# Constant-tile products of TensorE at the three residual normalisations of a two-layer diffusion step: left out

## The chip, the core and the metric

One NeuronCore of a Trainium2 chip runs the whole program. The metric is the device time of one execution in microseconds (us). TensorE (PE) multiplies, VectorE (DVE) and ScalarE (ACT) do elementwise work, GpSimd (POOL) helps them, and SyncE (SP) issues most of the transfers.

## What is computed

Two groups of 128 tokens (context tokens and latent tokens, 1024 channels) go through two layers. Each layer is an input projection, a short convolution and a differential attention side by side, a gated merge and an output projection; then a channel mixer, which is a dense SwiGLU in layer 0 and eight experts of which each token takes two in layer 1. After each of the two halves of a layer stands a residual with a layer norm, and what follows reads the result through a modulation by shift and scale:

```python
xp = layer_norm(ALPHA * xp + mp[2] * m_p, ln1_g[l], ln1_b[l])
hp = modulate(xp, mp[3], mp[4])          # x * (1 + scale) + shift
f_p = swiglu(hp, ...)                    # layer 0; moe_swiglu in layer 1
xp = layer_norm(ALPHA * xp + mp[5] * f_p, ln2_g[l], ln2_b[l])
```

The same lines run for the latent tokens (xs). All of it is in 32-bit floats.

## The kernel before

**Products.** Each weight matrix is cut into tiles of up to 512 columns by 128 rows of contraction. To keep the accuracy of 32-bit floats, each operand is split into a high part (`w_hi`, `xT_hi`) and a rest (`w_lo`, `xT_lo`), and `mm3` (L1308 to L1312) multiplies high by high, rest by high and high by rest, so three products per tile. The weights come through a ring of three slots in SBUF (`raw`); ACT writes `w_hi` (L568), DVE or POOL writes `w_lo` (L846, L466), and PE multiplies. Order on each engine is that of the program text; semaphores join the engines.

**A residual normalisation.** There are three places where the output of one half is normalised and handed to the next product inside the program: behind the token mixer of layer 0 (n = 0), behind the dense mixer of layer 0 (n = 1), and behind the token mixer of layer 1 (n = 2). They are called stop 1, stop 2 and stop 3 here. The fourth, behind the experts, ends the program and has no product behind it. At each stop the groups g = 0 and g = 1 follow each other: `rows_by_group` finishes the last weight tile for g = 0 first, so that DVE can add the residual of g = 0 and take its statistics while PE multiplies for g = 1. Then, for each group, ACT takes the root (L572), DVE turns it into a scale (L857, L858), ACT writes the normalised rows `xhat` (L579), PE transposes them in eight 128 by 128 pieces (`transpose_xhat`, L1381), ACT and DVE apply shift and scale (L586, L875), ACT writes `xT_hi` (L591) and DVE writes `xT_lo` (L881), whose semaphore `mod_ok` lets PE go on.

**What PE does behind the transposes.** At stops 1 and 2 comes `first_block` (L1320). It multiplies all of g = 0 first, in two halves of 12 products of 512 columns; between the halves stand the transposes of g = 1 (L1326). Then it waits for `mod_ok` of g = 1 and does 24 products for that. At stop 3 the transposes of g = 1 follow those of g = 0 directly in PE's program, and the router's 24 products (L1679 to L1681) come once both groups are modulated; the plan of the experts is then made on DVE, rows are scattered and gathered by DMA, and the passes over the experts begin with `gather` (L1448).

**The constant tiles.** `r_hi` and `r_lo` hold the router's weights, which don't change in an execution. `idle_products(n)` multiplies pieces of them n times into `bank[2]`, whose content nobody reads. At each stop it runs with n = 8 ahead of the transposes of g = 0 and with n = 16 behind them: 72 products in all, at stops 1 and 3 behind a wait for `r_parts`.

Of the kernel before, what the change touches and what calls it, by code (L numbers as in the profile page):

```python
# [12 lines left out]
P = 128  # L13
# [14 lines left out]
COL = 512  # L28
# [13 lines left out]
CHUNKS = len(DOWN)  # L42
PER_EXPERT = 2 * CHUNKS + len(DOWN)
JOBS = HEADS * G
IDLE_BEFORE, IDLE_BEHIND = 8, 16


PASSES = NE + 3
# [9 lines left out]
def program(nc, a, out):  # L58
    with ExitStack() as ctx:
        def sb(name, shape, dt=F32):  # L60
            return ctx.enter_context(nc.sbuf_tensor(name, shape, dt))

        def sem(name):
            return ctx.enter_context(nc.semaphore(name))
# [39 lines left out]
        r_hi = sb("r_hi", [P, KD, 66], F32R)  # L104
        r_lo = sb("r_lo", [P, KD, 66], F32R)
# [15 lines left out]
        bank = [ctx.enter_context(nc.psum_tensor(f"bank{i}", [P, COL], F32)) for i in range(8)]  # L121
# [57 lines left out]
        def head(b0, j):  # L179
# [45 lines left out]
        r_zero, r_parts, r_mm, r_row, r_col, r_max, r_exp = (  # L225
            sem(n) for n in ("r_zero", "r_parts", "r_mm", "r_row", "r_col", "r_max", "r_exp"))
# [27 lines left out]
        def half_at(l, tick):  # L254
            if not PARTS < tick < 9 * PARTS:
                return None
            if l == 0:
                return None if tick % PARTS == 0 else 2 * QUAD * quads(l)[0] + tick // PARTS * 3 - 3 + tick % PARTS - 1
            return None if tick % 2 == 0 else 2 * QUAD * quads(l)[0] + (tick - PARTS) // 2
# [5 lines left out]
        def quad_turned(l, tick):  # L265
            if tick % 2 == 1:
                return None
            return quad_done(l, tick - 2) if quad_done(l, tick - 2) is not None else quad_done(l, tick - 3)

        stream = [("ada", n // 2, n % 2) for n in range(2 * QUAD)]  # L270
        for l in range(DEPTH):
            needed = [(PARTS * (r - 1) + 2 * half + 1, 0, ("weights", turn0[l] * SLOTS + r, half))
                      for r in range(Q_LAYER * SLOTS) for half in range(2)]
            for tick in range(TICKS):
                n = half_at(l, tick)
                if n is not None:
                    needed.append((tick, 1, ("ada", n // 2, n % 2)))
            stream += [entry for _, _, entry in sorted(needed)]
            if l == 0:
                stream += [("weights", d, half) for d in range(Q_LAYER * SLOTS, turn0[1] * SLOTS) for half in range(2)]  # L280
# [548 lines left out]
        def _(dve):  # L829
# [242 lines left out]
            def rotate_sums(b):  # L1072
                x1, x2, t4, _, _ = rotated(b)
                V.tensor_tensor(x1, t4[0], t4[1], ALU.subtract)
                then(V.tensor_tensor(x2, t4[2], t4[3], ALU.add))
# [231 lines left out]
        def _(pe):  # L1307
# [73 lines left out]
            def transpose_xhat(n, g):  # L1381
                pe.wait_ge(xhat_ok, G * n + g + 1)
                for k in range(KD):
                    ins = pe.transpose(bank[4 * g + k // 4][:, (k % 4) * T:(k % 4 + 1) * T],
                                       xhat[:, g, k * P:(k + 1) * P], ident[:, :])
                ins.then_inc(xhat_t, 1)

            idle_hi, idle_lo = (w[:, :, :].rearrange("p k e -> p (k e)") for w in (r_hi, r_lo))

            def idle_products(n):  # L1390
                for i in range(n):
                    pe.matmul(bank[2][:, :], idle_lo[:, 0:P], idle_hi[:, 0:COL], start=i == 0, stop=i == n - 1)

            def gates_turned(l):

                pe.wait_ge(ada_kept, (4, 6)[l])
                for i in range(2):
                    for g in range(G):
                        ins = pe.matmul(bank[0][0:KD, (G * i + g) * P:(G * i + g + 1) * P], adaT[:, l, 2 + 3 * i, :, g], ident[:, :],
                                        start=True, stop=True)  # L1400
                ins.then_inc(gate_t, 1)
# [124 lines left out]
            for l in range(DEPTH):  # L1526
                q0 = turn0[l]
                if l:
                    idle_products(IDLE_BEFORE)
                    transpose_xhat(2 * l, 0)  # L1530
                    idle_products(IDLE_BEHIND)

                def conv_transposes(c):

# [54 lines left out]
                for pos in range(IN_BLOCKS):  # L1589
                    n = IN_BLOCKS * l + pos  # L1590
# [7 lines left out]
                    for unit in range(PARTS):  # L1598
# [7 lines left out]
                        if quad_turned(l, tick) is not None:  # L1606
                            i = quad_turned(l, tick)
# [54 lines left out]
                pe.wait_ge(m_ok, 4 * l + 4)  # L1662
                rows_by_group(q0 + 1, 2, xT_hi, xT_lo, 4, 8)
                q0 += 2
                pe.wait_ge(r_parts, 2)
                idle_products(IDLE_BEFORE)
                transpose_xhat(2 * l + 1, 0)
                idle_products(IDLE_BEHIND)
                if l:
                    transpose_xhat(2 * l + 1, 1)  # L1670
                if l == 0:
# [2 lines left out]
                else:  # L1674
# [9 lines left out]
                    for g in range(G):  # L1684
                        ins = pe.matmul(bank[3][:, g * NE:(g + 1) * NE], logits[:, g * T:(g + 1) * T], ident[0:NE, 0:NE],
                                        start=True, stop=True)
# [9 lines left out]
                    for i, terms in enumerate((((before, 0),), ((all_ones, 0), (before, 1)), ((all_ones, 0), (all_ones, 1)))):  # L1696
                        for t, (m, g) in enumerate(terms):
                            ins = pe.matmul(bank[2][:, 64 + i * NE:64 + (i + 1) * NE], m[:, :], one_hot[:, g, :],
                                            start=t == 0, stop=t == len(terms) - 1)
# [43 lines left out]
```

## Time and profile before

| | |
|---|---|
| median of 3 runs | 1231.74 us (1231.68 to 1233.32) |
| the profiled execution, its own time | 1232.15 us |
| its span, first to last instruction | 1230.3 us |
| mean granted clock of TensorE | 0.967 of full speed |
| busy, share of the span | PE 92%, DVE 69%, ACT 57%, POOL 11% |
| stop 1, stop 2, stop 3 in the trace | from 304.3, from 501.6, from 760.8 us |

The span is the stretch of the trace; the time is what the device reports for the same execution, 1.85 us more. A share of busy time is a mean over the whole program, so what a stop costs is read from its own stretch. The granted clock is 1.0 at 2.4 GHz and 0.5 at 1.2 GHz.

### The profile page before, as it was taken

The page shows a single profiled execution, that of the slowest core. Times are in us where ns is not written, and L with a number is a line of the kernel's source. Part 1 is how long each engine was busy: PE and PEld are TensorE (multiplying, and loading weights), DVE is VectorE, ACT ScalarE, POOL GpSimd, SP SyncE. Part 2 cuts the span into 40 slices and gives each one's busy share as a digit, 9 for nine tenths or more (in the row PEclk, how much of TensorE's full clock was granted, in tenths as well). Part 3 has the DMA queues.
Part 4 walks back from the last instruction along what each step waited for, and adds up shares of the span by engine and source line. Part 5 has one row for each costly group of instructions (what it writes and reads, how often), then busy time and mean ns, then how long its engine had stood idle before and what let it go on. Part 6 is the DMA issues. An engine that isn't in the chain of part 4 may idle for free.

```text
span 1230.3 us, 15641 instructions
## 1 busy us (share of the span) xinstructions
PE 1129.3 (92%) x5533; PEld 892.6 (73%) x5533; DVE 852.8 (69%) x1203; ACT 707.1 (57%) x1008; POOL 133.7 (11%) x142
## 2 busy tenths in 40 slices
PE   5699999999999999899999999379999999999980
PEld 1466667887788888766667887368878888888870
DVE  1575657767575455696657676358889889889965
ACT  1444545644644444544545645268888888888862
POOL 5040000001170000440000002220000000000001
PEclk9799999999999999999999999689999999999995
DMA  9799997665469656488775664179999999999952
GB/s 328 278 365 330 318 322 254 203 186 197 140 213 411 222 178 196 132 273 299 261 264 202 215 206 162 57 270 376 375 376 385 377 379 383 379 378 385 376 198 101
DMA packets 167064, 336.78 MB, mean 274 GB/s; under 512 B 6704, under 2 KB 27296, under 8 KB 167008
## 3 DMA queue, kind: packets, MB, share of 16 engines
q1 hardware_dynamic: 158288, 307.78, 71.0%
q0 software_dynamic: 8688, 28.25, 6.7%
q8 instruction: 35, 0.57, 0.2%
q14 instruction: 21, 0.17, 0.0%
q10 hardware_dynamic: 32, 0.01, 0.0%
HBM read 318.68 MB, written 17.33 MB: 273 GB/s over the span
## 4 chain that ended last, share of the span: by engine, by line
PE 84%; ACT 5%; DVE 5%; DMA 3%; issue 2%; POOL 0%; ACTq 0%; SPq 0%; DVEq 0%; POOLq 0%
PE bank L1310 24%; PE bank L1312 24%; PE bank L1311 24%; PE bank L1504 4%; ACT w_hi L568 2%; DMA raw<-in_ada_w 1%; PE bank L1567 1%; PE bank L1585 1%; DVE xT_lo L881 1%; PE bank L1459 1%; PE bank L1575 1%; ACT work L586 1%; DVE w_lo L846 1%; ACT xT_hi L591 1%; PE bank L1448 1%
## 5 line engine op out<-in xcount | busy, mean ns | idle before, releaser
L846 DVE TENSOR_TENSOR w_lo<-raw,w_hi 128x1024 fp32r<-128x1024 f32 (+1 forms) x492 | 571.3, 1190 | 191.7 <-ACT w_hi L568 189.6
L568 ACT ACTIVATE w_hi<-raw 128x1024 fp32r<-128x1024 f32 (+1 forms) x504 | 500.8, 1008 | 314.6 <-PE bank L1312 314.5
L1310 PE MATMUL bank<-w_hi,xT_hi 128*128 128x512 f32 (+1 forms) x1056 | 414.5, 392 | 18.4 <-DVE w_lo L846 12.3
L1312 PE MATMUL bank<-w_lo,xT_hi 128*128 128x512 f32 (+1 forms) x1056 | 403.1, 382 | 0.0
L1311 PE MATMUL bank<-w_hi,xT_lo 128*128 128x512 f32 (+1 forms) x1056 | 402.4, 381 | 0.0
L1310 PEld LDWEIGHTS bank<-w_hi,xT_hi 128*128 128x128 f32 x1056 | 200.4, 190 | 62.4 <-issue 14.2
L1312 PEld LDWEIGHTS bank<-w_lo,xT_hi 128*128 128x128 f32 x1056 | 199.1, 189 | 35.8
L1311 PEld LDWEIGHTS bank<-w_hi,xT_lo 128*128 128x128 f32 x1056 | 199.7, 189 | 31.1
L1310 PE MATMUL bank<-w_hi,hT_hi 128*128 128x512 f32 x360 | 141.8, 394 | 0.0
L1312 PE MATMUL bank<-w_lo,hT_hi 128*128 128x512 f32 x360 | 140.5, 390 | 0.0
L1311 PE MATMUL bank<-w_hi,hT_lo 128*128 128x512 f32 x360 | 140.3, 390 | 0.0
L1312 PEld LDWEIGHTS bank<-w_lo,hT_hi 128*128 128x128 f32 x360 | 67.6, 188 | 14.3
L1310 PEld LDWEIGHTS bank<-w_hi,hT_hi 128*128 128x128 f32 x360 | 67.6, 188 | 13.6 <-issue 0.4
L1311 PEld LDWEIGHTS bank<-w_hi,hT_lo 128*128 128x128 f32 x360 | 67.6, 188 | 13.4
L1504 PE MATMUL bank<-raw,cond_st 128*32 128x512 f32 x384 | 56.1, 662 | 9.4 <-DMA raw<-in_ada_w 8.9
L723 ACT ACTIVATE qkT<-bank 128x256 f32<-128x256 f32 (+1 forms) x32 | 14.0, 438 | 73.7 <-PE bank L1557 41.5
L466 POOL TENSOR_TENSOR w_lo<-raw,w_hi 128x1024 fp32r<-128x1024 f32 x12 | 29.8, 2496 | 175.7 <-ACT w_hi L568 175.7
L539 POOL DMA_INDIRECT work<-y_rows,row_no x4 | 3.9, 966 | 388.9 <-DMA y_rows<-work 387.9
L1201 DVE TENSOR_SCALAR work<-bank,rsum 128x128 f32<-128x128 f32 x32 | 11.2, 351 | 45.9 <-PE bank L1585 45.9
L731 ACT ACTIVATE work<-bank,nmx 128x128 f32<-128x128 f32 (+1 forms) x64 | 26.4, 418 | 16.8 <-DVE nmx L1184 16.4
L1504 PEld LDWEIGHTS bank<-raw,cond_st 128*32 128x32 f32 x384 | 8.0, 112 | 32.3 <-DMA raw<-in_ada_w 18.1
L1182 DVE TENSOR_REDUCE mx<-bank 128x1 f32<-128x128 f32 (+1 forms) x64 | 19.9, 353 | 14.7 <-PE bank L1567 13.4
(236 smaller groups left out, 864.9 us busy)
## 6 DMA issues: line engine op xcount, KB each, us to landing
raw<-in_w_in SPq DMA_DIRECT2D x52, 1024.0 KB, 7.4
raw<-in_ada_w SPq DMA_DIRECT2D x48, 1024.0 KB, 7.5
raw<-in_moe_w_gate SPq DMA_DIRECT2D x32, 1024.0 KB, 7.4
raw<-in_moe_w_up SPq DMA_DIRECT2D x32, 1024.0 KB, 8.0
raw<-in_moe_w_down SPq DMA_DIRECT2D x32, 1024.0 KB, 7.8
raw<-in_moe_w_gate SPq DMA_DIRECT2D x16, 768.0 KB, 8.9
raw<-in_moe_w_up SPq DMA_DIRECT2D x16, 768.0 KB, 7.5
raw<-in_moe_w_down SPq DMA_DIRECT2D x16, 768.0 KB, 7.8
```

The source lines that it names most:

```text
L466: pool.tensor_tensor(w_lo[:, unit, 0:n], raw[:, r, at:at + n], w_hi[:, unit, 0:n].bitcast(F32), ALU.subtract)\
L568: nc.scalar.activation(w_hi[:, unit, 0:n], raw[:, r, at:at + n], ACT.Copy).then_inc(hi_done, 1)
L586: ins = nc.scalar.activation(modulated[:, g, k, :], bank[4 * g][:, k * T:(k + 1) * T], ACT.Identity, bias=modB[:, n, k, g:g + 1], scale=mo ...
L591: nc.scalar.activation(xT_hi[:, :, g, :], modulated[:, g, :, :], ACT.Copy).then_inc(mod_hi, 1)
L723: nc.scalar.activation(qkT[:, j % 2, 0:n], bank[QK][:, 0:n], ACT.Copy).then_inc(j_qkT, 1)
L731: ins = nc.scalar.activation(e_buf[:, j % 2, i, 0:n], scores(i)[:, 0:n], ACT.Exp, bias=nmx[:, j % 2, i:i + 1], scale=SCALE, accum_out=esum ...
L846: V.tensor_tensor(w_lo[:, unit, 0:n], raw[:, r, at:at + n], w_hi[:, unit, 0:n].bitcast(F32), ALU.subtract).then_inc(lo_done, 1)
L1182: ins = V.tensor_reduce(mx[:, y, i:i + 1], scores(i)[:, 0:n], AX_X, ALU.max)
L1310: pe.matmul(o, hi, wh, start=start, stop=False)
L1311: pe.matmul(o, lo, wh, start=False, stop=False)
L1312: return pe.matmul(o, hi, wl, start=False, stop=stop)
L1504: ins = pe.matmul(bank[ADA][32 * j:32 * j + 32, :], cond_st[:, 4 * half + j, at:at + 32], raw[:, r, c0:c0 + COL], start=v == 0 and half == ...
```

## The change

The 72 products on constant tiles are taken out, with the wait for `r_parts` ahead of them at stops 1 and 3. The router's own wait for `r_parts` (L1675) stays. Nothing is put in their place and nothing else is edited: where they stood, PE has no instruction and waits for the next semaphore.

```diff
-IDLE_BEFORE, IDLE_BEHIND = 8, 16
...
-            idle_hi, idle_lo = (w[:, :, :].rearrange("p k e -> p (k e)") for w in (r_hi, r_lo))
-
-            def idle_products(n):
-                for i in range(n):
-                    pe.matmul(bank[2][:, :], idle_lo[:, 0:P], idle_hi[:, 0:COL], start=i == 0, stop=i == n - 1)
-
...
                 if l:
-                    idle_products(IDLE_BEFORE)
                     transpose_xhat(2 * l, 0)
-                    idle_products(IDLE_BEHIND)
...
                 rows_by_group(q0 + 1, 2, xT_hi, xT_lo, 4, 8)
                 q0 += 2
-                pe.wait_ge(r_parts, 2)
-                idle_products(IDLE_BEFORE)
                 transpose_xhat(2 * l + 1, 0)
-                idle_products(IDLE_BEHIND)
                 if l:
                     transpose_xhat(2 * l + 1, 1)
```

On PE's own program at stop 3, before the change: the last products of the output projection, the constant tiles (L1392), the transposes (L1384) and the router's first products.

```order
L1312 MATMUL bank<-w_lo,xT_hi 128x512
L1392 MATMUL bank<-r_hi,r_lo 128x512 x8
L1384 MATMUL bank<-ident,work 128x128 x8
L1392 MATMUL bank<-r_hi,r_lo 128x512 x16
L1384 MATMUL bank<-ident,work 128x128 x8
L1679 MATMUL bank<-xT_hi,r_hi 66x256
```

The same place in the changed kernel, whose lines have moved up by 1 (12 for the router's):

```order
L1311 MATMUL bank<-w_lo,xT_hi 128x512
L1383 MATMUL bank<-ident,work 128x128 x16
L1667 MATMUL bank<-xT_hi,r_hi 66x256
L1668 MATMUL bank<-xT_hi,r_lo 66x256
L1669 MATMUL bank<-xT_lo,r_hi 66x256
```

The transposes of the two groups, 8 and 8, now stand side by side, each still behind its own wait for `xhat_ok`; no other instruction of any engine changes its place.

## Rows read from the trace of the kernel before

**Rows 1.** The page: the chain that ended last by engine; granted clock in 40 slices.

```profile
PE 84%; ACT 5%; DVE 5%; DMA 3%; issue 2%; POOL 0%; ACTq 0%; SPq 0%; DVEq 0%; POOLq 0%
...
PEclk9799999999999999999999999689999999999995
```

**Rows 2.** Timeline of PE at stop 1: start, us, operation, count, idle before it.

```profile
304.31 2.02 PE L1392 MATMUL bank<-r_hi,r_lo 128*128 128x512 f32 x8
307.79 1.09 PE L1384 MATMUL bank<-ident,work 128*128 128x128 f32 x8 [1.46 <-ACT work L579]
308.63 3.98 PE L1392 MATMUL bank<-r_hi,r_lo 128*128 128x512 f32 x16
312.89 0.50 PE L1310 MATMUL bank<-w_hi,xT_hi 128*128 128x512 f32 x1 [0.28 <-DVE xT_lo L881]
...
316.44 1.09 PE L1384 MATMUL bank<-ident,work 128*128 128x128 f32 x8 [0.52 <-ACT work L579]
...
321.48 0.50 PE L1310 MATMUL bank<-w_hi,xT_hi 128*128 128x512 f32 x1 [1.20 <-DVE xT_lo L881]
```

**Rows 3.** Timeline of PE at stop 2.

```profile
501.64 2.02 PE L1392 MATMUL bank<-r_hi,r_lo 128*128 128x512 f32 x8
504.15 1.09 PE L1384 MATMUL bank<-ident,work 128*128 128x128 f32 x8 [0.49 <-ACT work L579]
...
510.33 0.47 PE L1310 MATMUL bank<-w_hi,xT_hi 128*128 128x512 f32 x1 [1.35 <-DVE xT_lo L881]
...
513.64 1.09 PE L1384 MATMUL bank<-ident,work 128*128 128x128 f32 x8 [0.35 <-ACT work L579]
```

**Rows 4.** Timeline of PE at stop 3 and in the routing behind it.

```profile
760.84 2.02 PE L1392 MATMUL bank<-r_hi,r_lo 128*128 128x512 f32 x8
764.32 1.09 PE L1384 MATMUL bank<-ident,work 128*128 128x128 f32 x8 [1.46 <-ACT work L579]
...
772.91 1.09 PE L1384 MATMUL bank<-ident,work 128*128 128x128 f32 x8 [3.76 <-ACT work L579]
778.04 0.45 PE L1679 MATMUL bank<-xT_hi,r_hi 128*66 128x256 f32 x1 [4.04 <-DVE xT_lo L881]
...
787.62 0.58 PE L1698 MATMUL bank<-one_hot,before 128*128 128x8 f32 x2 [2.30 <-DVEq L966]
```

**Rows 5.** Windows of 1 us: length, busy (count) of five engines, granted clock, DMA, GB/s.

```profile
50.00:51.00 1.00, 1.00 (x5) 0.77 (x5) 0.00 (x0) 0.00 (x0) 0.00 (x0) 0.80 1.01 383
774.00:775.00 1.00, 0.00 (x1) 0.00 (x0) 0.96 (x3) 0.96 (x3) 0.00 (x0) 0.51 0.00 0
780.00:781.00 1.00, 1.00 (x7) 1.00 (x7) 0.00 (x0) 0.00 (x0) 0.00 (x0) 0.58 0.00 0
787.00:788.00 1.00, 0.38 (x2) 0.38 (x3) 0.75 (x5) 0.00 (x0) 0.00 (x0) 0.84 0.00 0
811.00:812.00 1.00, 1.00 (x4) 0.75 (x4) 0.00 (x0) 0.63 (x1) 0.00 (x0) 0.72 1.03 391
```

**Rows 6.** Timeline of PE: first product of the program's first block.

```profile
45.35 0.77 PE L1310 MATMUL bank<-w_hi,xT_hi 128*128 128x512 f32 x1 [9.83 <-DVE w_lo L846]
```

**Rows 7.** Timeline of PE: the first gather and the first expert product.

```profile
804.43 1.97 PE L1448 MATMUL bank<-ident,work 128*128 128x128 f32 x8 [14.51 <-DMA work<-x_rows]
...
808.41 0.80 PE L1310 MATMUL bank<-w_hi,xT_hi 128*128 128x512 f32 x1 [2.01 <-DVE xT_lo L1014]
```

**Rows 8.** The chain in order of time (start, us): a product at either clock.

```profile
322.45 0.23 PE bank L1310
...
810.06 0.43 PE bank L1310
```

**Rows 9.** All waits of PE from 519 to 760 us: in total, times, longest.

```profile
PE bank L1310 <- DVE xT_lo L881: 1.2, 1, 1.2
```

**Rows 10.** Timeline of DVE at stop 3: the rests of g = 0 and g = 1.

```profile
768.14 1.23 DVE L881 TENSOR_TENSOR xT_lo<-work,xT_hi 128x1024 fp32r<-128x1024 f32 x1 [1.25 <-ACT xT_hi L591]
...
776.67 1.23 DVE L881 TENSOR_TENSOR xT_lo<-work,xT_hi 128x1024 fp32r<-128x1024 f32 x1 [1.26 <-ACT xT_hi L591]
```

## The prediction, made before the changed kernel ran

> **What bounds the kernel now.** I read the chain that ended last first, because it says whose time is the kernel's time: 84% of it is PE [rows 1]. Then the row of granted clocks on the page: it is near full speed everywhere but at the start, in one slice past the middle and at the end [rows 1]. So outside those places PE works at 2.4 GHz and without a break. Third, the timeline of PE at the three stops [rows 2 to 4]. The reader is to see there that PE is not what the stops wait for. The transposes of g = 0 start when ACT has written the normalised rows (1.46, 0.49 and 1.46 us of idle time after the 8 constant products), and the next real product starts when DVE has written `xT_lo` (0.28 and 1.35 us after the 16 constant products at stops 1 and 2). The constant products lie wholly inside waits, with at least 0.28 us to spare. Last, the waits of PE behind a stop: from 519 to 760 us there is one wait of 1.2 us, the one for g = 1 in `first_block`, and no other [rows 9]. A delay of PE in `first_block` is therefore never caught up: it goes to the end one for one.
>
> **What the removal saves.** Nothing directly. All 72 products are in front of waits that end later than they do, so the transposes and the first products start when they did. Nor do the other engines gain by a quiet PE: the same DVE operation took 1.23 us at 768.14, mostly under constant products, and 1.23 us at 776.67 with PE stopped [rows 10]. The wait for `r_parts` was satisfied long before. I cost all of that at 0, with DVE, ACT and their semaphores as the cover.
>
> **What the removal uncovers: the clock.** The change leaves PE without products for longer. Counting about 0.15 us for the last product to run out (my reading of the spacing of products), stop 1 becomes: nothing from 304.46 to 307.79 (3.33 us), transposes of 1.09 us, nothing from 308.88 to 312.89 (4.01 us) [rows 2]. Stop 2: 501.79 to 504.15 (2.36 us), transposes, then 505.24 to 510.33 (5.09 us) [rows 3]. Stop 3: 760.99 to 764.32 (3.33 us), transposes, then 765.41 to 772.91 (7.50 us), transposes, and 4.04 us as now [rows 4].
>
> The trace has two places to compare. At stop 3 the last constant product ends at 772.91 - 3.76 = 769.15; PE does nothing but 8 transposes from then on, and the 1 us window that starts at 774.00 has a clock of 0.51, so the clock fell at 774.0, 4.9 us after the last product and right behind the transposes [rows 4, 5]. After the router PE stopped at 787.62 - 2.30 = 785.32 and the window at 787 has 0.84: x us at 1.0 and the rest at 0.5 give x = 0.68, a fall at 787.68, only 2.4 us after PE stopped [rows 4, 5]. Against this, none of the stretches that hold constant products shows a low clock in the slices of stops 1 and 2 [rows 1]. Without products for 8.4, 8.5 and 11.9 us but for 1.09 us of transposes, all three stops are longer than the 4.9 us in which the clock fell. I take it that it falls in each.
>
> The Trainium skill (TensorE: Matmul & The Clock Gate, Part 4: PE-mode transpose) says that transposes don't count as PE activity in the same way as products. By that rule stop 1 is one quiet stretch, and this trace agrees: the clock fell at 774.0 in spite of 8 transposes in the 4.9 us ahead. Were they to count in full, the sum below would shrink to the rival "no fall".
>
> **How long it stays low.** Three times in the trace PE resumes at 0.5, and the clock rises: work from 45.35, rise at 50.40 (0.80 in the window at 50); from 778.04, rise at 780.84 (0.58); from 808.41, rise at 811.56 (0.72) [rows 4 to 7]. That is 5.05, 2.80 and 3.15 us, mean 3.67. The spread is not explained by the work, so I treat it as a draw between 2.8 and 5.05.
>
> **The sum.** A product on the path takes 0.23 us at the high and 0.43 us at the low clock [rows 8], so of each us at the low clock 1 - 0.23/0.43 = 0.465 us is lost; 3.67 us lose 1.71 us.
> 1. Stop 1, first half of `first_block`: its 12 products end 0.52 us before the transposes of g = 1 may start [rows 2], so 1.71 - 0.52 = 1.19 us reach those transposes, and through modulation the whole of g = 1. From the end of these transposes to the first product of g = 1 DVE and ACT need 3.95 us; the second half of g = 0, 12 products, fits in it (2.8 us) once the clock is up. Bounds: 2.80 and 5.05 us low give 0.78 and 1.83.
> 2. Stop 2, the same with 0.35 us to spare [rows 3]: 1.36 us. Bounds 0.95 and 2.00.
> 3. Transposes of g = 0 met by a low clock. Eight take 1.97 us low and 1.09 us high: 0.88 more [rows 2, 7], all on the path. They start 3.33, 2.36 and 3.33 us after the last product. The falls seen came 2.4 and 4.9 us after; between these I choose chances of 0.4, 0.1 and 0.4: 0.9 x 0.88 = 0.79 us. Bounds 0 and 2.64.
> 4. Stop 3, transposes of g = 1: surely low in the changed kernel, 7.5 us into a quiet stretch. They were at the high clock in this execution, but the fall came right behind them, so before they will be low in about every second execution; the difference to a median is 0.44 us. Bounds 0 and 0.88.
> 5. The router, the first gather and the first expert products meet the low clock already. Their rises are in the 3.67 us mean, so I add 0.
>
> Sum: 1.19 + 1.36 + 0.79 + 0.44 = 3.78 us. The profiled execution took 1232.15 us, 1.85 us more than its span of 1230.3. That is 0.41 us above the median of the three runs, and since the rises and falls are drawn anew in each execution, I compare medians: 1232.15 + 3.78 - 0.41 = 1235.5 us, 0.31% slower.
>
> The Trainium skill (TensorE: Matmul & The Clock Gate, HAM oscillation) prices a low clock at half of the time that it lasts. By that rule 3.67 us would cost 1.84 us, each of the first two terms would be 0.13 us larger and the result 1235.8 us. I go by the row, 0.465, as the price per product is measured here.
>
> **The rivals.**
> - *The clock low at all three stops* (above), chance 0.70, time 1235.5, own range 1233.4 to 1237.5.
> - *No fall at stops 1 and 2.* If the transposes count as activity, the quiet pieces are 3.3 and 4.0 us, or 2.4 and 5.1. For it: the one fall inside a stop of this trace came 4.9 us after the last product, and no piece of these stops alone is longer than 5.1 us. Against it: the fall after only 2.4 us, right behind 16 transposes. Then only terms 3 and 4 of stop 3 are left, 0.35 + 0.44, or nothing: 1231.7 to 1232.5. Chance 0.14.
> - *The low clock lasts through the first half and the transposes of g = 1.* Then 12 products lose 12 x 0.20 = 2.4 us, the transposes 0.88, less 0.5: 2.8 us at each block, 5.6 + 0.79 + 0.44 = 6.8, so 1238.5. For it: one rise took 5.05 us, and 12 low products last 5.16. Against: the two others took about 3. Chance 0.13.
> - *Faster: the 16 constant products sometimes hold up the first product.* At stop 1 they end just 0.28 us before it [rows 2]. If the clock were low inside a stop already, 16 of them would take 16 x 0.43 = 6.9 instead of 3.98 us and delay `first_block` by 2.9 - 0.28 = 2.6 us. It decides if the median execution of before has that: then removing them gives about 1231.7 - 2.6 = 1229.1. Against it: the profiled execution shows full clock there, and the three times lie within 1.64 us. Chance 0.03.
>
> **How the numbers follow.** 1235.5 is the likeliest case's. About 0.2%, 2.5 us, is what a measurement of this kernel can tell from no change, so "slower" starts at 1234.2. Of the 0.70 some 0.09 ends below that, since two early rises and high-clock transposes give 1.73 + 0 + 0.4 = 2.1 us. Slower: 0.61 + 0.13 = 0.74. Same: 0.14 + 0.09 = 0.23. Faster: 0.03. The range for 8 in 10 runs from 1233.0, which leaves out "no fall", to 1237.8, which takes in the likely case with its late rises and leaves out most of the late-rise rival.
>
> **What the profile after should show.** The granted clock 0.5 from somewhere in 307 to 310 us to about 317, again near 507 to 514, and from about 765 instead of 774. The first products at stops 1 and 2 at 0.63 us long as at the program's start, 0.43 apart, and their transposes of g = 1 1.2 to 1.4 us later than 3.55 and 3.31 us after the first product. Transposes of g = 1 at stop 3 of about 1.97 us. No new wait anywhere else, and ACT, DVE and POOL rows with the same durations. I am wrong if the page's clock row keeps its nines at stops 1 and 2, or if PE finds time to catch up behind the block.

## The result and the profile after

The changed kernel took 1234.88 us (median of 20 runs, 1232.52 to 1237.10), the kernel before 1231.74 us (median of 20, 1230.81 to 1235.56). The medians lie 3.14 us apart; the ratio is 1.0021 with a 95% interval of 1.0014 to 1.0028, so the change costs 1.7 to 3.4 us. That is slower, as forecast, and near the lower edge of what the forecast called slower (from 1234.2 us); the interval reaches below that edge, but not to zero.

The profiled execution of the changed kernel took 1233.77 us with a span of 1232.0 us; it lies 1.1 us below the median of its 20. The clock row of its page answers to the one in [rows 1]:

```profile
PEclk7799999999899999899999999679999999999995
```

Two slices that were nines before are eights now, the one with stop 1 and the one with stop 2. (The slice with the first gather goes from 8 to 7: the rise there is at 813.3 instead of 811.56. The sevens at the start differ between the executions of kernels with the same code there.) The timeline of PE at the three stops, with the columns of [rows 2 to 4]:

```profile
306.18 1.09 PE L1383 MATMUL bank<-ident,work 128*128 128x128 f32 x8 [3.28 <-ACT work L578]
311.28 0.79 PE L1309 MATMUL bank<-w_hi,xT_hi 128*128 128x512 f32 x1 [4.00 <-DVE xT_lo L880]
311.87 0.63 PE L1310 MATMUL bank<-w_hi,xT_lo 128*128 128x512 f32 x1
312.30 0.63 PE L1311 MATMUL bank<-w_lo,xT_hi 128*128 128x512 f32 x1
...
315.58 0.39 PE L1311 MATMUL bank<-w_lo,xT_hi 128*128 128x512 f32 x1
315.82 1.03 PE L1383 MATMUL bank<-ident,work 128*128 128x128 f32 x8
...
320.80 0.50 PE L1309 MATMUL bank<-w_hi,xT_hi 128*128 128x512 f32 x1 [1.22 <-DVE xT_lo L880]
...
503.47 1.09 PE L1383 MATMUL bank<-ident,work 128*128 128x128 f32 x8 [2.34 <-ACT work L578]
509.60 0.77 PE L1309 MATMUL bank<-w_hi,xT_hi 128*128 128x512 f32 x1 [5.03 <-DVE xT_lo L880]
...
518.94 0.50 PE L1309 MATMUL bank<-w_hi,xT_hi 128*128 128x512 f32 x1 [1.21 <-DVE xT_lo L880]
...
764.52 1.11 PE L1383 MATMUL bank<-ident,work 128*128 128x128 f32 x8 [3.28 <-ACT work L578]
773.13 1.97 PE L1383 MATMUL bank<-ident,work 128*128 128x128 f32 x8 [7.50 <-ACT work L578]
779.14 0.45 PE L1667 MATMUL bank<-xT_hi,r_hi 128*66 128x256 f32 x1 [4.04 <-DVE xT_lo L880]
```

The quiet pieces have the lengths worked out ahead (3.3 and 4.0, 2.3 and 5.0, 3.3 and 7.5 us). The first block of stop 1 begins with products 0.43 us apart. Its transposes of g = 1 now follow the first half without a gap, where there were 0.52 us before, and start 4.54 us after the first product instead of 3.55 [rows 2]. At stop 3 the transposes of g = 1 take 1.97 instead of 1.09 us [rows 4]. Windows of 1 us around the falls and rises (length, busy of PE, PEld, DVE, ACT, POOL, granted clock, DMA share, GB/s):

```profile
308.00:309.00 1.00, 0.00 (x0) 0.00 (x0) 0.75 (x3) 0.97 (x4) 1.00 (x1) 0.54 1.04 408
314.00:315.00 1.00, 1.00 (x4) 0.80 (x3) 0.00 (x0) 0.74 (x1) 0.00 (x0) 0.55 0.31 41
506.00:507.00 1.00, 0.00 (x0) 0.00 (x0) 0.93 (x3) 0.17 (x1) 1.00 (x1) 0.53 0.79 254
512.00:513.00 1.00, 1.00 (x4) 0.80 (x3) 0.00 (x0) 0.86 (x1) 1.00 (x3) 0.56 0.66 49
765.00:766.00 1.00, 0.63 (x6) 0.38 (x4) 0.31 (x2) 0.69 (x2) 0.50 (x1) 0.73 0.00 0
```

A fall in a window whose mean clock is c lies (c - 0.5)/0.5 of a us into it, a rise (1 - c)/0.5. The clock was at 1.2 GHz from 308.1 to 314.9, from 506.1 to 512.9, and from 765.5 on. It rose 3.6 and 3.3 us after the first product of the blocks. Behind the blocks nothing is caught up: from the first product of g = 1 at stop 1 to the transposes of stop 2 both traces take 182.67 us.

One measure is used for the kernels in the table: the length of a stop in the trace, from the start of the transposes of g = 0 to the first product of g = 1 (stops 1 and 2) or of the router (stop 3). It holds nothing of the rest of the program.

| profiled execution | stop 1 | stop 2 | stop 3 |
|---|---|---|---|
| before | 13.69 | 14.53 | 13.72 |
| changed | 14.62 | 15.47 | 14.62 |
| without products at stop 3 only | 13.69 | 14.52 | 15.43 |
| without products at stops 1 and 2 only | 15.17 | 15.33 | 14.60 |
| without the 8 ahead | 13.67 | 14.57 | 14.61 |
| without the 16 behind | 14.66 | 15.52 | 14.59 |
| transposes in place of products | 13.70 | 14.52 | 13.72 |
| 24 behind at stops 1 and 2 | 14.28 | 14.53 | 14.19 |

The three stops of the changed kernel are 0.93, 0.94 and 0.90 us longer than before, 2.77 together. The profiled pair differs by 1.62 us in its own time, since the first block of the program began 1.38 us earlier in the execution of the changed kernel (43.97 against 45.35), in front of everything that the change touches. Where a stop 3 that keeps its products is longer than 13.72, its transposes of g = 1 met a low clock.

### The profile page after: what moved, and what is told of

Its sections match the earlier page's. It is cut to its first block, busy times and chain, and to the rows that moved or that the text cites. A ratio compares the mean times of both kernels' runs of the same rounds, so it can differ in the third digit from the quotient of the medians.

```text
span 1232.0 us, 15497 instructions
## 1 busy us (share of the span) xinstructions
PE 1116.1 (91%) x5461; PEld 882.6 (72%) x5461; DVE 852.7 (69%) x1203; ACT 707.3 (57%) x1008; POOL 133.3 (11%) x142
## 4 chain that ended last, share of the span: by engine, by line
PE 84%; ACT 5%; DVE 5%; DMA 3%; issue 2%; POOL 0%; ACTq 0%; SPq 0%; DVEq 0%; POOLq 0%
PE bank L1309 24%; PE bank L1311 24%; PE bank L1310 24%; PE bank L1497 4%; ACT w_hi L567 2%; DMA raw<-in_ada_w 1%; PE bank L1558 1%; PE bank L1576 1%; DVE xT_lo L880 1%; PE bank L1452 1%; PE bank L1566 1%; ACT work L585 1%; DVE w_lo L845 1%; ACT xT_hi L590 1%; PE bank L1441 1%
```

## The experiments

Each kernel is the one before with the edit shown (in the last but one: the version of the section ahead of it with the edit shown), and its time is compared with that kernel's on the same chip: median 1231.84 us for the first four, 1231.67 for the next four, 1231.65 for the last two. In the lines of context, `idle_products(IDLE_BEFORE)` stands ahead of the transposes of g = 0 and `idle_products(IDLE_BEHIND)` behind them.

### Products taken out at stop 3 only

```diff
                 pe.wait_ge(r_parts, 2)
-                idle_products(IDLE_BEFORE)
+                if l == 0:
+                    idle_products(IDLE_BEFORE)
                 transpose_xhat(2 * l + 1, 0)
-                idle_products(IDLE_BEHIND)
+                if l == 0:
+                    idle_products(IDLE_BEHIND)
```

> The 24 constant products are taken out at stop 3 only; stops 1 and 2 keep theirs. Clock theory: full clock at stops 1 and 2, the clock down from about 765 us instead of 774, the eight transposes of g = 1 at 1.97 us instead of 1.09. From the transposes of g = 0 to the router's first product 14.6 instead of 13.7 us in the trace. Median 0.4 to 1.2 us above the kernel before. Rival (products cost nothing and save nothing there, the clock is low at stop 3 anyway): within 0.3 us.

Measured 1233.20 us, 1.36 above before; ratio 1.0013 (1.0004 to 1.0022). Stops 1 and 2 are as before in the table, stop 3 is 1.71 us longer, twice what I had expected, because here the clock fell at 761.6 already and both sets of transposes were low. The median lies just above my 0.4 to 1.2. Timeline of PE at stop 3:

```profile
762.87 1.94 PE L1384 MATMUL bank<-ident,work 128*128 128x128 f32 x8 [3.37 <-ACT work L579]
772.30 1.97 PE L1384 MATMUL bank<-ident,work 128*128 128x128 f32 x8 [7.50 <-ACT work L579]
```

The rival that stop 3 costs nothing is out: its upper bound of 0.3 us lies below the interval, which begins at 0.5.

### Products taken out at stops 1 and 2 only

```diff
                 if l:
-                    idle_products(IDLE_BEFORE)
                     transpose_xhat(2 * l, 0)
-                    idle_products(IDLE_BEHIND)
...
                 pe.wait_ge(r_parts, 2)
-                idle_products(IDLE_BEFORE)
+                if l:
+                    idle_products(IDLE_BEFORE)
                 transpose_xhat(2 * l + 1, 0)
-                idle_products(IDLE_BEHIND)
+                if l:
+                    idle_products(IDLE_BEHIND)
```

> The constant products are taken out at stops 1 and 2 only; stop 3 keeps its 24. Clock theory: each first block begins with products 0.43 us apart, its stretch from the transposes of g = 0 to the first product of g = 1 is 0.9 to 2.9 us longer than before, and the median is 2 to 3 us above the kernel before. Rival (the loss of the whole change sits in stop 3 and the routing): within 0.5 us of before.

Measured 1235.10 us, 3.26 above before; ratio 1.0023 (1.0013 to 1.0034). The greater part of the cost is at the two first blocks. Stop 1 is 1.48 us longer in this execution, since the clock fell before the transposes of g = 0; stop 2 is 0.80 us longer, a little less than the 0.9 expected. Timeline of PE at stop 1, and at stop 3, which is not edited here:

```profile
307.23 1.94 PE L1384 MATMUL bank<-ident,work 128*128 128x128 f32 x8 [3.37 <-ACT work L579]
313.17 0.79 PE L1310 MATMUL bank<-w_hi,xT_hi 128*128 128x512 f32 x1 [4.00 <-DVE xT_lo L881]
...
774.65 1.97 PE L1384 MATMUL bank<-ident,work 128*128 128x128 f32 x8 [3.77 <-ACT work L579]
```

From the transposes of g = 0 to the first product it is 5.94 us here and 5.10 before [rows 2]: low transposes cost 0.84 us at stop 1. The last row shows the transposes of g = 1 low at a stop 3 that has its products: the kernel before doesn't always have them at 2.4 GHz, as it had in [rows 4]. The two parts sum to 4.6 us, the whole change costs 3.1; the intervals of the three (0.5 to 2.7, 1.6 to 4.2, 1.7 to 3.4 us) are wide enough for that, so no interaction is shown. The rival that the whole loss sits in stop 3 is out.

### Only the 8 ahead, and only the 16 behind

```diff
-IDLE_BEFORE, IDLE_BEHIND = 8, 16
+IDLE_BEFORE, IDLE_BEHIND = 0, 16
```

> Only the 8 products ahead of the transposes of g = 0 are taken out at all three stops; the 16 behind stay. Clock theory: quiet stretches of 2.4 to 3.3 us and the transposes, so the clock falls in some executions at some stops and not in others. Where it falls, the 16 products run 0.43 us apart until it rises, end later than 0.28 us before the first product and hold it up by 1 to 2 us. Median 0.5 to 2 us above before, spread between executions larger than before. Rival (only the stretch behind the transposes matters): within 0.3 us of before.

```diff
-IDLE_BEFORE, IDLE_BEHIND = 8, 16
+IDLE_BEFORE, IDLE_BEHIND = 8, 0
```

> Only the 16 products behind the transposes of g = 0 are taken out at all three stops; the 8 ahead stay. Clock theory: quiet pieces of 4.0, 5.1 and 7.5 us behind the transposes, the clock falls in each, g = 0 transposes at full clock. Nearly the whole cost of the change is there: median 2.3 to 3.3 us above before. Rival (a quiet piece of 4 to 5 us is short enough at stops 1 and 2): 0.3 to 1 us above before, from stop 3 alone.

Without the 8 ahead 1234.29 us, 2.45 above (ratio 1.0017, 1.0008 to 1.0026, runs from 1231.53 to 1236.08); without the 16 behind 1234.61, 2.77 above (ratio 1.0019, 1.0010 to 1.0027). To leave either part unfilled costs nearly as much as to leave both. The times don't tell the two kernels apart. The second is as expected; the first lies above its 0.5 to 2 us, and its runs spread no more than those of the kernel before (4.6 us, against 4.75 of the 20 runs above). Both rivals are out: their upper bounds of 0.3 and 1 us lie below the intervals, which begin at 1.0 and 1.2.

In the traces they differ. Without the 16 behind, the clock fell at all three stops, at 309.6, 507.6 and 770.4, and the stops are 0.97, 0.99 and 0.87 us longer, with the transposes of g = 0 at full clock. Without the 8 ahead, stop 1 kept its clock and the length of before, and at stops 2 and 3 the fall came before the transposes. Timeline of PE there:

```profile
503.51 1.97 PE L1384 MATMUL bank<-ident,work 128*128 128x128 f32 x8 [2.34 <-ACT work L579]
505.13 4.67 PE L1392 MATMUL bank<-r_hi,r_lo 128*128 128x512 f32 x16
509.69 0.47 PE L1310 MATMUL bank<-w_hi,xT_hi 128*128 128x512 f32 x1
...
763.78 1.94 PE L1384 MATMUL bank<-ident,work 128*128 128x128 f32 x8 [3.37 <-ACT work L579]
765.38 5.84 PE L1392 MATMUL bank<-r_hi,r_lo 128*128 128x512 f32 x16
```

At stop 3 the 16 products took 5.84 us instead of the 3.98 at full clock. At stop 2 they took 4.67 and fitted in the wait. The transposes there took 0.88 us more, and yet stop 2 is only 0.04 us longer than before. The reason is on DVE, in its timeline:

```profile
502.82 2.75 DVE L894 SCALAR_TENSOR_TENSOR x<-x,work 128x1024 f32<-128x1024 f32 x1
505.61 1.37 DVE L875 TENSOR_SCALAR work<-bank,modA,modB 128x128 f32<-128x128 f32 x4
```

DVE adds the residual of g = 1 until 505.57 and can't modulate g = 0 earlier, while the low transposes end at 505.48. At stop 2 their length is covered by DVE. So the stops of this execution are 0.91 us longer together, while the median is 2.45 above before. This execution (1233.16 us) is 1.1 us below its median; where the other executions lose more isn't shown.

### Transposes in the place of the products

```diff
-IDLE_BEFORE, IDLE_BEHIND = 8, 16
+IDLE_BEFORE, IDLE_BEHIND = 18, 32
...
-                    pe.matmul(bank[2][:, :], idle_lo[:, 0:P], idle_hi[:, 0:COL], start=i == 0, stop=i == n - 1)
+                    pe.transpose(bank[2][:, i % 4 * T:(i % 4 + 1) * T], ident[:, :], ident[:, :])
```

> The constant products of the kernel before are replaced by transposes of the identity, which fill nearly the same stretches at the high clock: 18 for the 8 ahead and 32 for the 16 behind (0.105 us each high, 0.215 low). If transposes keep the clock up as products do: granted clock 1.0 at stops 1 and 2 and a time within 0.5 us of the kernel before. If they don't (the theory, after the fall at 774.0): the clock falls at the stops, the 32 transposes take up to 6.9 instead of 3.4 us and hold up the first product by up to 2.6 us, and the first block runs low: 5 to 10 us above before.

Measured 1232.04 us, 0.37 above before; ratio 1.0005 (0.9996 to 1.0014): no difference that can be told. The granted clock of the stretches with the three stops, in windows of 8 us:

```profile
304.00:312.00 8.00, 6.67 (x60) 6.31 (x58) 5.66 (x9) 5.64 (x10) 4.65 (x2) 1.00 0.40 131
501.00:509.00 8.00, 7.17 (x61) 6.56 (x59) 6.71 (x11) 5.47 (x9) 7.26 (x3) 1.00 0.36 115
760.00:768.00 8.00, 6.67 (x58) 6.26 (x57) 5.22 (x9) 5.64 (x10) 5.09 (x3) 1.00 0.01 2
```

Full clock, with transposes and nothing else in the gaps that the products had filled. My theory expected the opposite, and that part of it has fallen: a dense run of transposes keeps the clock up here as products do. Behind 8 transposes in a long quiet stretch it came down all the same; so that fall, at 774.0, doesn't show that transposes don't count.

### More products around stop 3, products at the start, and both

```diff
-            def idle_products(n):
+            def idle_products(n, b=2):
                 for i in range(n):
-                    pe.matmul(bank[2][:, :], idle_lo[:, 0:P], idle_hi[:, 0:COL], start=i == 0, stop=i == n - 1)
+                    pe.matmul(bank[b][:, :], idle_lo[:, 0:P], idle_hi[:, 0:COL], start=i == 0, stop=i == n - 1)
...
-                idle_products(IDLE_BEHIND)
+                idle_products((IDLE_BEHIND, 28)[l])
                 if l:
                     transpose_xhat(2 * l + 1, 1)
+                    idle_products(IDLE_BEHIND)
...
+                    idle_products(8, 0)
                     pe.wait_ge(mask_ok, 1)
...
                     ins.then_inc(pos_mm, 1)
+                    idle_products(48, 0)
                     gather(0)
+                    idle_products(4, 3)
```

> The kernel before with more constant products around stop 3: 28 instead of 16 behind the transposes of g = 0, 16 behind those of g = 1, 8 in the wait for the mask, 48 in the wait for the first gather and 4 behind it. Clock theory: granted clock 1.0 from 760 to 820 us; the router's products 0.12 apart from the first (1.3 us less), the small products of the plan 0.3 us less, the gather 1.09 instead of 1.97 us (0.88 less), the first expert products at 0.23 us from the start (1.7 us less), the transposes of g = 1 always high (0.4 less): 3.5 to 4.8 us below before, if none of them holds anything up. Rival (the low clock there costs nothing, since the routing waits for DVE and DMA): within 0.5 us of before.

The second argument is the bank that is written. Measured 1228.23 us, 3.44 below before; ratio 0.9970 (0.9958 to 0.9981), so 2.3 to 5.2 us: at the lower edge of the clock theory's range, and far from the rival's. PE's timeline:

```profile
770.88 1.09 PE L1384 MATMUL bank<-ident,work 128*128 128x128 f32 x8 [1.03 <-ACT work L579]
771.73 3.98 PE L1392 MATMUL bank<-r_hi,r_lo 128*128 128x512 f32 x16
776.01 0.31 PE L1680 MATMUL bank<-xT_hi,r_hi 128*66 128x256 f32 x1 [0.31 <-DVE xT_lo L881]
779.52 0.61 PE L1686 MATMUL bank<-ident,work 8*128 8x8 f32 x4 [0.50 <-DVE work L948]
...
800.14 1.97 PE L1448 MATMUL bank<-ident,work 128*128 128x128 f32 x8 [3.24 <-DMA work<-x_rows]
```

The router, from its first product to the next transposes, takes 3.51 us here and 4.78 in the trace of before. The gather is still low: the last 3.24 us ahead of it were quiet and the clock fell at 798.9, to rise at 805.7. The gather's 0.88 us and a part of what the first expert products were to give are therefore not in this gain.

```diff
+        h_zero = sem("h_zero")
...
+            V.memset(hT_hi[:, 0:3, :, :].bitcast(F32), 0.0).then_inc(h_zero, 1)
...
             ada_turn(0, bank[2][:, 0:4 * G * QUAD])
+            pe.wait_ge(h_zero, 1)
+            zero = hT_hi[:, 0:3, :, :].rearrange("p k g t -> p (k g t)")
+            for i in range(28):
+                pe.matmul(bank[3][:, :], zero[:, 0:P], zero[:, P:P + COL], start=i == 0, stop=i == 27)
```

> The kernel before with 28 constant products (of zeros) in the wait of 9.8 us ahead of the program's first block. Clock theory: the clock is up again before the first block, whose products start 0.23 us apart: 1.3 to 2.4 us below before. Rivals: the first block is bound by the split weights of DVE and ACT (no gain), or products of zeros don't lift the clock (no gain, clock low until 4 us into the block as before).

Measured 1230.74 us, 0.93 below before; ratio 0.9990 (0.9981 to 0.9999). It is a small gain, below the expected 1.3 to 2.4 us, whose larger part the interval (0.1 to 2.3) doesn't exclude. In the trace the whole expected gain is there: full clock from 28.5 us up to stop 3, through the products of zeros (33.80 to 40.44) and the 3.35 quiet us behind them, and from the first block's first product to stop 1's constant products 256.57 us (43.79 to 300.36), against 258.96 before (45.35 to 304.31), 2.39 less. In the same execution the first expert products met a low clock for 5.1 us instead of 3.15, and the transposes of g = 1 at stop 3 took 1.78 instead of 1.09 us, in code that isn't edited. Whether such differences between executions are where the median has lost the rest is open.

With both edits:

> Both of the last two together: constant products at all quiet stretches but the end. Clock theory: the gains add, 5 to 7 us below before (about 1225.7 us). Rival: one of them moves a limit to elsewhere and the sum is clearly less than the parts.

Measured 1225.60 us, 6.07 below before; ratio 0.9946 (0.9934 to 0.9959), so 5.0 to 8.1 us. The rival of a sum clearly below the parts is out; the parts give 4.4 us by their medians, and the intervals are too wide to tell 6.1 from that. In this trace the clock was low when the products of zeros began (at 35.00 us) and rose at 40.8, under them.

### 56 products in the wait for the gather

```diff
-                    idle_products(48, 0)
+                    idle_products(56, 0)
```

> The version with constant products at all quiet stretches, with 56 instead of 48 of them in the wait for the first gather, since with 48 the last 3.24 us before the gather were quiet, the clock fell ahead of it and the gather and the first expert products ran low. Clock theory: full clock from 41 us to the end of the experts, the gather 1.09 instead of 1.97 us and no low products behind it: 1.5 to 2 us below the version with 48, 7.5 to 8.5 us below the kernel before. Rival (the 56 hold up the gather, whose rows arrive earlier than they end): not faster than the version with 48.

Measured 1224.88 us, 6.77 below before; ratio 0.9946 (0.9932 to 0.9959). In the trace it does what was meant: full clock from 42 to 1192 us, behind the last expert, and the gather at 1.09 us.

```profile
785.84 13.31 PE L1394 MATMUL bank<-r_hi,r_lo 128*128 128x512 f32 x56
800.46 1.09 PE L1450 MATMUL bank<-ident,work 128*128 128x128 f32 x8 [1.31 <-DMA work<-x_rows]
```

The median gained 0.7 of the expected 1.5 to 2 us on the version with 48, and the ratios are the same, so this step isn't shown in the time, and the 7.5 to 8.5 us below the kernel before weren't reached. Both versions beat the kernel before.

### 24 products behind, at stops 1 and 2

```diff
...
                     transpose_xhat(2 * l, 0)
-                    idle_products(IDLE_BEHIND)
+                    idle_products(24)
...
-                idle_products(IDLE_BEHIND)
+                idle_products((24, IDLE_BEHIND)[l])
```

> The kernel before with 24 instead of 16 constant products behind the transposes of g = 0 at stops 1 and 2. Each costs 0.25 us of PE. If waiting products in PE's queue hold up the first product as soon as they outlast its wait: first block 1.55 us later at stop 1 and 0.5 us at stop 2, clock high, 2.0 us above before. If PE's queue lets the first product pass them or the modulation is what counts anyway: within 0.5 us of before.

Measured 1233.08 us, 1.43 above before; ratio 1.0009 (1.0000 to 1.0018): less than expected, with an interval that begins at zero. PE's timeline at stop 1:

```profile
307.67 1.09 PE L1384 MATMUL bank<-ident,work 128*128 128x128 f32 x8 [1.46 <-ACT work L579]
...
314.19 0.40 PE L1310 MATMUL bank<-w_hi,xT_hi 128*128 128x512 f32 x1
...
316.97 1.03 PE L1384 MATMUL bank<-ident,work 128*128 128x128 f32 x8
```

The products do hold up what is queued behind them: the first product comes 6.52 us after the transposes instead of 5.10. But only 0.59 us of this reach the length of stop 1 and none that of stop 2, since the first half of `first_block` has time to spare. My 2.0 us had left that out. The clock stayed at 1.0 at both stops.

## Why the prediction was right, step by step

**The mechanism** holds. Nothing is saved directly: of before and after, the waits in front of the transposes end at the same work. The clock fell at all three stops of the changed kernel, and the time goes with it in both directions: the four kernels with a part of the products taken out are 1.4 to 3.3 us slower, the four with more gaps filled 0.9 to 6.8 us faster, and other work in the same gaps costs nothing. Only the kernel with 24 behind gets its longer stop 1 from something else, products in the way.

**Terms 1 and 2**, the first halves of the blocks, were 1.19 and 1.36 us, and the traces give 0.93 and 0.94 (changed kernel), 0.97 and 0.99 (without the 16 behind). The rises came 3.6 and 3.3 us after the first product, so the loss of PE was about right; the time to spare was set too low. I took it from the idle column, which counts from the modelled end of the last product. PE can start the next instruction one pitch after the start of the last one. Timeline of before, the last product of the first half:

```profile
315.54 0.39 PE L1312 MATMUL bank<-w_lo,xT_hi 128*128 128x512 f32 x1
```

In the changed kernel the transposes start 0.24 us after such a product (315.58 to 315.82). Here they could have started at 315.78 and did at 316.44 [rows 2], so 0.66 us were to spare and not 0.52; 3.62 x 0.465 - 0.66 = 1.02, against 0.93 measured. At stop 2 the same reading gives 0.50 to spare instead of 0.35, and 3.28 x 0.465 - 0.50 = 1.03, against 0.94.

**Term 3**, low transposes of g = 0, was 0.79 us for chances of 0.4, 0.1 and 0.4. In the profiled executions without products ahead they were low in three of six at stops 1 and 3, and in one of three at stop 2. The price is 0.84 us at stop 1, about as taken, but nothing at stop 2, where DVE covers it: "all on the path" was wrong there. With one half for stops 1 and 3 it is 0.84 us.

**Term 4**, the transposes of g = 1 at stop 3, was 0.44: 0.88 in the changed kernel, less what the kernel before pays in some executions. In the other kernels that keep their 24 products at stop 3 they took 1.97, 1.78 and 1.57 us (products out at stops 1 and 2; products at the start; 24 behind). With the 1.09 of before that is 0.51 us above the high clock on average, 0.37 left for the change; "about every second execution" is fair, from four executions.

**Term 5**, put at 0, was right: from the router's first product to the first expert product it is 30.37 us before and 30.38 in the changed kernel.

With the first three terms as the traces give them and the fourth as forecast, 0.93 + 0.94 + 0.84 + 0.44 = 3.15 us, against 3.14 between the medians of 20. That they meet so closely is luck: they come from single executions. The forecast of 3.78 was 0.64 too high, and the first two terms together are 0.68 too large.

**The two rules of the Trainium skill.** The Trainium skill (TensorE: Matmul & The Clock Gate, HAM oscillation) has a low clock cost half of its time; the row's 0.465 lay nearer, as with one half the loss at stop 1 would be 3.62 x 0.5 - 0.66 = 1.15 us and 0.93 was measured. For the Trainium skill's rule that transposes don't count as activity in the same way (TensorE: Matmul & The Clock Gate, Part 4: PE-mode transpose) the prediction said that the trace agreed. It doesn't: in the kernel with transposes in place of products the clock stayed at 2.4 GHz. The 8 transposes with quiet on both sides, which I had read as a proof of it, are none. So the rival "if transposes count, no fall" was built wrongly: a dense run of them keeps the clock up, and with 8 among quiet pieces it falls all the same.

**The other rivals.** "No fall" is out for the same traces. The late rise didn't occur at stops 1 and 2 in any trace here: the six rises that came there after the first product of a block (changed kernel, products out at stops 1 and 2, without the 16 behind) took 3.00 to 3.73 us. Elsewhere rises took up to 5.45 us (first block of the kernel without the 8 ahead), so other executions may well have it. The rival on the faster side, products that hold up the first product, exists as a mechanism (24 behind: 1.4 us later), but needs more products, or products at a lower clock, than the kernel before had in its trace.

## What to carry to other kernels

Look at what PE does in a wait before taking "useless" work out: work that nobody reads may be what keeps the clock at 2.4 GHz for the block behind the wait. It has to cover most of the wait, on both sides of short useful bursts (1.46 us left open kept the clock in each trace here; 3.24 us lost it in two, 3.35 kept it in one): filling one part and not the other left 2.5 to 2.8 of 3.1 us of the cost. It must not outlast the wait by more than what the next block has to spare, and that is read from the starts of rows, not from the idle column.

## What the hardware showed beyond the expectation

- Dense transposes of 128x128 in 32-bit floats, 0.11 us apart, kept the granted clock at 1.0 as products did.
- At the program's first block, at stops 1 and 2, at the router and at the first expert product the clock rose 2.80 to 5.45 us after PE took up its work, with a mean of 4.1 us over the 33 cases of ten traces (left out where constant products ran just ahead); the prediction's three cases gave 3.67. At the stops without all of their products it fell 2.1 us (stop 1 of the kernel without products at stops 1 and 2, for one) to 5.8 us (stop 3 of the kernel without the 16 behind) after the last product. With equal code it was low at a given row in one execution and not in another. I take this for the reason why runs of one kernel spread by 4 to 5 us, before (1230.81 to 1235.56) and changed; it was not tested.
- Products of zeros held the clock (kernel with products at the start: 1.0 from 28.5 us up to stop 3). In the two kernels with all gaps filled it rose under them, at 40.8 and 41.8 us, 5.8 us after the first of them.
